# Norm rows loaded once and spread by products with ones, gate tiles ahead of pool and q, early lent homes, first loads on two queues

**Profiler page.** How to read it: one execution, slowest core, us unless ns; L and a number is a source line. 1 busy time by engine, 2 the same in 40 slices (tenths; PEclk the granted TensorE clock), 3 DMA queues, 4 the chain that set the end, 5 groups by cost and what they waited for, 6 DMA issues and landing times.

```text
span 330.9 us, 4615 instructions; the slowest of 8 cores (328.0 to 330.9 us)
## 1 busy us (share of the span) xinstructions
PE 295.8 (89%) x1857; PEld 155.1 (47%) x1857; DVE 143.8 (43%) x344; ACT 114.3 (35%) x241; POOL 47.7 (14%) x71
## 2 busy tenths in 40 slices
PE   0699999999999998999998999999999999677674
PEld 0488888846465444646462422384633333221111
DVE  0667989986988648666461310122101110000001
ACT  1784247078864473404015432232202211000001
POOL 0000000000001889898100000000000000000000
PEclk9999999999999999999999999999999999997999
DMA  7997999689999999999999999999999999999991
GB/s 155 311 309 283 327 343 337 255 235 316 328 352 315 335 332 340 340 344 337 340 343 344 317 301 359 333 337 345 345 335 339 339 339 343 333 332 344 308 328 42
DMA packets 16293, 104.49 MB, mean 316 GB/s; under 512 B 1936, under 2 KB 2448, under 8 KB 4624
## 3 DMA queue, kind: packets, MB, share of 16 engines
q1 hardware_dynamic: 15120, 101.51, 91.9%
q10 hardware_dynamic: 1152, 2.69, 2.5%
HBM read 103.93 MB, written 0.26 MB: 315 GB/s over the span
## 4 chain that ended last, share of the span: by engine, by line
PE 69%; DMA 20%; DVE 5%; ACT 3%; issue 1%; SPq 1%; DVEq 0%; ACTq 0%
PE ps L362 24%; DMA ring<-wall 12%; DMA buf<-wall 7%; PE ps L398 5%; PE ps L401 5%; PE ps L406 4%; PE ps L476 4%; PE ps L355 4%; PE ps L484 2%; PE ps L521 2%; PE ps L830 2%; PE ps L852 2%; PE ps L804 2%; PE ps L837 2%; PE ps L707 1%
## 5 line engine op out<-in xcount | busy, mean ns | idle before, releaser
L398 PE MATMUL ps<-x_hi,w_hi 128*128 128x512 f32 x64 | 26.8, 418 | 11.0 <-ACT w_hi L940 11.0
L362 PE MATMUL ps<-ring,h_last 128*64 128x512 f32 x120 | 29.4, 600 | 0.0
L362 PE MATMUL ps<-ring,buf 128*64 128x512 f32 x88 | 22.1, 624 | 7.0 <-DMA ring<-wall 6.3
L362 PE MATMUL ps<-ring,lhs 128*64 128x512 f32 x120 | 27.0, 595 | 0.4 <-DVE lhs L1564 0.4
L401 PE MATMUL ps<-x_lo,w_hi 128*128 128x512 f32 x64 | 26.1, 408 | 0.0
L932 POOL TENSOR_TENSOR a_conv<-tap_tmp,a_conv 128x256 f32<-128x256 f32 x30 | 22.7, 758 | 2.4
L930 POOL TENSOR_TENSOR tap_tmp<-a_feat,cols 128x256 f32<-128x256 f32 x31 | 20.7, 667 | 3.3 <-DVEq L1366 0.9
L1614 DVE TENSOR_TENSOR lhs<-ps,rows 128x512 f32<-128x512 f32 x1 | 0.7, 693 | 46.6 <-ACT rstd L1187 46.6
L398 PEld LDWEIGHTS ps<-x_hi,w_hi 128*128 128x128 f32 x64 | 12.8, 200 | 14.4 <-ACT w_hi L940 11.6
L1256 DVE SCALAR_TENSOR_TENSOR buf<-buf,cols 128x509 f32<-128x509 f32 (+2 forms) x24 | 18.0, 750 | 0.8
L940 ACT ACTIVATE buf<-ps 128x512 f32<-128x512 f32 (+1 forms) x14 | 7.5, 534 | 27.6 <-PE ps L355 11.1
(11 more groups left out here) (287 smaller groups left out, 489.0 us busy)
## 6 DMA issues: line engine op xcount, KB each, us to landing
ring<-wall SPq DMA_DIRECT2D x64, 1024.0 KB, 23.2
buf<-wall SPq DMA_DIRECT2D x18, 1024.0 KB, 25.6
late_ring<-wall SPq DMA_DIRECT2D x6, 1024.0 KB, 31.4
buf<-x_t SPq DMA_DIRECT2D x4, 512.0 KB, 11.1
ring<-wall SPq DMA_DIRECT2D x4, 512.0 KB, 20.0
mem_buf<-wall SPq DMA_DIRECT2D x2, 1024.0 KB, 9.1
buf<-wall SPq DMA_DIRECT2D x4, 512.0 KB, 26.7
mem_buf<-mem_d ACTq DMA_DIRECT2D x1, 1024.0 KB, 13.9
```

Of the source, the lines that this page charges most:

```text
L362: ins = t.matmul(ps[e * 64:e * 64 + 64, bank, :], left, w[:, e * HALF:(e + 1) * HALF], start=first, stop=last)
L398: t.matmul(ps[:, n % HEADS, :], w, x_hi[:, k, :], start=k == 0, stop=False)
```

**Timings so far.**

| what | before |
|---|---|
| time, median of 3 runs (lowest to highest) | 333.29 us (333.23 to 333.34) |
| profiled execution: time; span of its slowest core, core 5 | 332.79 us; 330.9 us |
| TensorE busy; VectorE; ScalarE; GpSimd (share of the span) | 89%; 43%; 35%; 14% |
| moved by DMA; mean rate over the span | 104.49 MB; 316 GB/s |
| of it queue q1 (SyncE); queue q10 (ScalarE) | 101.51 MB; 2.69 MB |
| longest wait of SyncE's queue for one of the kv products | 13.7 us |

**Task.**

```python
def reference(x, mem, ...):
    x = x + hybrid_mixer(rmsnorm(x, norm_mix), w_in, ...)          # conv, delta rule, gMLP and pool branches
    x = x + memory_cross_attention(rmsnorm(x, norm_xa), mem, norm_mem, xa_wq, xa_wkv, xa_wo)
    x = x + squared_relu_mlp(rmsnorm(x, norm_mlp), mlp_w1, mlp_w2)
    return rmsnorm(x, norm_f)

# of the mixer
z = h @ w_in                                    # conv, q, k, v, dgate, u, vg, pool and four gates of 1024
vg = layernorm(vg, gm_ln_g, gm_ln_b)            # gm_g, gm_b: rows of 512
o = rmsnorm(o, dn_norm_g) * silu(dgate)         # dn_g: a row of 128
merged = sum(sigmoid(gates) * (branches @ w_branch))
return merged @ w_out
```

**Patch.** The host lays the stream out in another order: kv, conv, u_dgate, gate_p, pool_vg, q, gate_c and on as before; TensorE takes the stages in that order, with other PSUM banks and with the delta rule's products at other points. Three buffers (2, 4 and 3) are lent at the very start for one unit each (units 4, 8 and 13), so that 14 places take part before the first unit is used; they are lent again later as before. The rows of gm_g, gm_b and dn_g are loaded to one partition, and spread to 128 by products with a column of ones into PSUM and copied out; the row of norm_f likewise, at w2. The first loads: cols goes on ScalarE's queue, the first weights and x alternate on SyncE's, x is loaded in five parts instead of four, VectorE makes the first `w_hi`, and four products of ones run on TensorE before the first data.

```diff
-SLABS = [("kv", 8), ("conv", 8), ("pool_vg", 8), ("q", 4), ("u_dgate", 8), ("gate_p", 8), ("gate_c", 8),
+SLABS = [("kv", 8), ("conv", 8), ("u_dgate", 8), ("gate_p", 8), ("pool_vg", 8), ("q", 4), ("gate_c", 8),
...
-LENT = [(RING - 1 + end("kv"), RING - 1 + end("kv")),
-        (RING + end("kv"), end("gate_o") - 1),
-        (RING + 1 + end("pool_vg"), end("xk", 4) - 1),
+LENT = [(4, 4), (8, 8), (13, 13),
+        (RING + 3 + end("kv"), end("gate_o") - 1),
+        (RING + 2 + end("gate_p"), end("xk", 4) - 1),
         (RING + 2 + end("gate_c", 4), None),
         (RING + 3 + end("gate_c", 6), None),
         (RING + 3 + end("proj_c", 2), None),
@@ -70,8 +70,11 @@
         (RING + 5 + end("proj_a"), None), (RING + 6 + end("proj_a"), None),
         (RING + 7 + end("proj_a"), None)]
 PLACES = RING + len(LENT)
+
+
+AGAIN = {RING + 7: RING, RING + 6: RING + 1, RING + 9: RING + 2}
...
-X_PARTS = [(0, 2), (2, 4), (4, 6), (6, 8)]
+X_PARTS = [(0, 2), (2, 4), (4, 6), (6, 7), (7, 8)]
...
-GATE_BANK = (0, 1, 0, 0)
+GATE_BANK = (1, 1, 0, 0)
...
-        places = ([ring[:, n, :] for n in range(RING)] + [buf[:, 3, :], mem_buf[:, 1, :], buf[:, 0, :], buf[:, 6, :], buf[:, 4, :]]
+        places = ([ring[:, n, :] for n in range(RING)] + [buf[:, 2, :], buf[:, 4, :], buf[:, 3, :], mem_buf[:, 1, :], buf[:, 0, :], buf[:, 6, :], buf[:, 4, :]]
...
+        row_src, norm_src = buf[0:1, 0, 0:NROWS - 8], h_last[0:1, :, :].rearrange("p k t -> p (k t)")
+        x_sq = buf[:, 0:2, :].rearrange("p a (k t) -> p (a k) t", t=T)
...
-            sp.dma_start(cols[:, :], cols_d).then_inc(s["cols_in"], 16)
             for n, (first, after) in enumerate(X_PARTS):
                 sp.dma_start(xin[:, first:after, :], x_t[:, first:after, :]).then_inc(slice_in[n], 16)
                 if n == 0:
                     sp.dma_start(ring[:, 0, 0:D], wall[0][:, 0:D]).then_inc(part_in, 16)
+                elif n == 1:
                     sp.dma_start(ring[:, 0, D:2 * D], wall[0][:, D:2 * D]).then_inc(raw_in[0], 16)
 
-            lent_free = [(s["sq_sum"], 1), (unit_done, end("kv")), (s["v_t"], HEADS), (s["lv_t"], 2 * HEADS),
+            lent_free = [None, None, None, (unit_done, end("kv")), (s["v_t"], HEADS), (s["lv_t"], 2 * HEADS),
...
-                        pe.wait_ge(s["u_gelu"], 1)
-                        pe.wait_ge(s["dg_silu"], 1)
-                    elif b == 2:
-                        pe.wait_ge(s["sig_ready"], 1)
-                    else:
+                    elif b == 3:
...
-            for part in range(0, KT, 2):
+            pe.wait_ge(s["ones_ready"], 1)
+            for n in range(4):
+                t.matmul(ps[:, 7, :], ones[:, :], ones[:, 0:1].to_broadcast([P, HALF]), start=True, stop=True)
+            pe.wait_ge(s["late_in"], 16)
+            for n in range(3):
+                w = min(HALF, NROWS - 8 - n * HALF)
+                ins = t.matmul(ps[:, 4 + n, 0:w], ones[0:1, :], row_src[:, n * HALF:n * HALF + w], start=True, stop=True)
+            ins.then_inc(s["small_mm"], 1)
+            for ks in (range(0, 4), range(4, 6), range(6, KT)):
                 for n in range(2):
-                    if part == 0:
-                        pe.wait_ge(s["w_hi"], n + 1)
-                    high(n, (part, part + 1))
+                    if ks[0] == 0:
+                        pe.wait_ge(*((s["w_hi"], n) if n else (s["w_hi0"], 1)))
+                    high(n, ks)
...
+            pe.wait_ge(s["row_copied"], 3)
...
-            pe.wait_ge(s["kv_taken"], 8)
-            pool_vg(range(0, 2))
-            with_history(0, a_tok).then_inc(s["branch_tr"], 1)
-            pool_vg(range(2, 5))
-            pool_vg(range(5, KT))
-            value_tokens()
...
-                pe.wait_ge(s["z_copied"], 4)
-                product("u_dgate", 1, own, kts=kts)
+                product("u_dgate", 2, own, kts=kts)
...
+            pe.wait_ge(s["kv_taken"], 8)
+            u_dgate(range(0, 4))
+            pe.wait_ge(s["a_tok"], 1)
+            with_history(0, a_tok).then_inc(s["branch_tr"], 1)
+            u_dgate(range(4, KT))
+            gate_p(list(range(0, KT)))
+            value_tokens()
+            pe.wait_ge(s["u_gelu"], 1)
+            pe.wait_ge(s["dg_silu"], 1)
+            pool_vg(range(0, 4))
+            pool_vg(range(4, KT))
             q_own()
+            level_products(0, 32)
             q_history()
             pool_sums()
-            u_dgate(range(0, KT))
-            gate_p([0, 1, 2])
+            level_corrections(0, 32)
+            gate_c([0, 1])
             pool_weights()
-            gate_p([3, 4])
-            level_products(0, 32)
-            gate_p([5, 6, 7])
-            q_features()
-            level_corrections(0, 32)
-            gate_c([0, 1, 2])
+            gate_c([2])
             quarters_back()
             mix()
             gate_c([3])
             level_products(1, 64)
-            gate_c([4, 5])
+            gate_c([4])
+            q_features()
+            gate_c([5])
             level_corrections(1, 64)
             gate_c([6, 7])
-            q_norms()
...
+            pe.wait_ge(s["rows_in"], 16 * 3)
+            pe.wait_ge(s["relu"], 1)
+            for e in range(2):
+                ins = t.matmul(ps[e * 64:e * 64 + 64, 4, :], ones[0:1, 0:64], norm_src[:, e * HALF:(e + 1) * HALF], start=True, stop=True)
+            ins.then_inc(s["branch_mm"], 1)
...
+            pool.wait_ge(unit_done, 9)
...
-            pool.wait_ge(unit_done, RING + end("kv"))
+            pool.wait_ge(unit_done, 14)
...
+            act.dma_start(row_src, rows_d[8:NROWS].unsqueeze(0)).then_inc(s["late_in"], 16)
+            act.dma_start(cols[:, :], cols_d).then_inc(s["cols_in"], 16)
             act.wait_ge(s["ones_ready"], 1)
             a.activation(soft[:, 15:16], ones[:, 0:1], ACT.Sqrt)
             act.wait_ge(s["cols_in"], 16)
-            x_high(0)
-            x_high(1)
-            high(0)
+            for k in range(0, 4):
+                x_high(k)
             high(1)
-            for k in range(2, KT):
+            for k in range(4, KT):
                 x_high(k)
             act.dma_start(rows[:, 0:8], rows_d[0:8].partition_broadcast(P)).then_inc(s["rows_in"], 16)
+            act.wait_ge(s["small_mm"], NTH["row_mm"])
             for n in range(2):
                 a.activation(x_sq[:, 4 * n:4 * n + 4, :], xin[:, 4 * n:4 * n + 4, :], ACT.Square).then_inc(s["x_squared"], 1)
             high(2)
-            act.dma_start(rows[:, 8:NROWS], rows_d[8:NROWS].partition_broadcast(P)).then_inc(s["late_in"], 16)
+            for n in range(2):
+                copy(rows[:, 8 + n * HALF:8 + (n + 1) * HALF], ps[:, 4 + n, :], "row_copied")
+            copy(rows[:, 8 + D:NROWS], ps[:, 6, 0:NROWS - 8 - D], "row_copied")
...
-            for dst, src in ((resid, x_own), (norm_f, norm_f_d)):
-                act.dma_start(dst, src).then_inc(s["rows_in"], 16)
+            act.dma_start(resid, x_own).then_inc(s["rows_in"], 16)
...
+            act.dma_start(norm_src, norm_f_d.unsqueeze(0)).then_inc(s["rows_in"], 16)
...
+            dve.wait_ge(part_in, 16)
+            v.tensor_copy(w_hi[:, 0, :], ring[:, 0, 0:D]).then_inc(s["w_hi0"], 1)
             dve.wait_ge(s["cols_in"], 16)
             x_low(0)
             x_low(1)
             low(0)
+            x_low(2)
+            x_low(3)
             low(1)
-            for k in range(2, KT):
+            for k in range(4, KT):
...
+            dve.wait_ge(unit_done, 5)
...
-            dve.wait_ge(s["rows_in"], 16 * 3)
+            dve.wait_ge(s["rows_in"], 16 * 2)
...
+            dve.wait_ge(s["branch_mm"], NTH["norm_mm"])
+            done(v.tensor_copy(norm_f, ps[:, 4, :]))
...
-        "norm_f_d": halves(np.repeat(ar(norm_f)[None], OWN, 0)),
+        "norm_f_d": ar(norm_f),
```

More of the change, by code:

```diff
@@ L72 @@
 PLACES = RING + len(LENT)
+AGAIN = {RING + 7: RING, RING + 6: RING + 1, RING + 9: RING + 2}
 PLACE = []
-_order, _filled, _last = list(range(RING)), [0] * PLACES, [None] * PLACES
+_order, _filled, _last = list(range(RING)), [int(n in AGAIN) for n in range(PLACES)], [None] * PLACES
 for _u in range(NU):
@@ L99 @@
 NTH = {}
-for _names in ("ms_mm rstd_mm bd_mm bd_t gam_mm", "pool_sum_mm pool_w_mm mix_mm qsum_mm attn_mm",
+for _names in ("row_mm ms_mm rstd_mm bd_mm bd_t gam_mm", "pool_sum_mm pool_w_mm mix_mm qsum_mm attn_mm norm_mm",
                "a_t q_t c_t a_back a_norm_t o_t"):
@@ L275, in trunk @@
         moments, soft, norm = small[:, 17, :], small[:, 18, :], small[:, 19, :]
-        raw_in = [sem(f"raw_in{n}") for n in range(PLACES)]
+        raw_in = [None if n in AGAIN else sem(f"raw_in{n}") for n in range(PLACES)]
+        for second, first in AGAIN.items():
+            raw_in[second] = raw_in[first]
         part_in = sem("part_in")
@@ L282, in trunk @@
         pool_step = sem("pool_step")
-        names = ("piece_t branch_tr branch_mm small_mm w_hi w_lo x_hi x_lo wbd_ready res_ready res_sq res_sum "
```

(78 more changed lines are left out.)

4 lines of the change are left out of this document (1 added, 3 removed).

**Estimate beforehand.** The stream of weights was taken to set the end: 333.3 us, less 8.2 us (5.7 for the closed hole, 2.5 for fewer bytes), plus 1.8 us of new gaps, gave 326.9 us, with 325.3 to 329.4 us in 8 cases of 10.

**Effect.** The kernel now needs 1.1% less time.

| | before | after |
|---|---|---|
| time, median (lowest to highest) | 333.31 us (333.23 to 333.81), 4 runs | 329.61 us (328.42 to 330.84), 4 runs |
| ratio, 95% interval | | 0.9887 (0.9849 to 0.9924) |
| spans of the eight cores in the profiled execution | 328.0 to 330.9 us, median 329.7 | 324.2 to 327.9 us, median 325.1 |
| moved by DMA | 104.49 MB | 103.66 MB |

A forecast was written before the change was run, and what follows sets the result against it.

The forecast's parts named there:

- the stream sets the end: Chain of waits closes with 33.65 and 24.25 us waiting for weights; earlier stream arrival moves the end, mid-kernel engine work does not.
- the hole at 60 to 75 us closes, 5.7 us: Stream dry during kv products, 1.96 MB missing; three more early homes, 9 us of stream, should close it, gaining 5.7 us.
- 0.85 MB less are 2.5 us less, added to the first term: Rows copied to 128 partitions, 576 and 256 KB, become a few KB: 2.5 us, together with the hole 8.2 us.
- the first term: Closing the dry stretch of the stream at 60 to 75 us, worth 5.7 us at 344 GB/s.
- 1 to 3 us of new gaps come, at units 20 and 28: Stream running ahead meets slow releases of conv and pool_vg; 1 to 3 us lost, 1.8 us in the sum.
- the other way that I had feared: Lent buffers and late pool_vg move the hole to 100 to 125 us, growing 8.2 us or more; about 335 us; slower 0.04.
- the new order lies in stages over which the stream has slack: Added products with ones, copies and new order lie where the stream has slack, so they do not move the end.
- the early products of ones and the changed first loads let kv end earlier: At the start, the early clock and changed first loads help kv to end only a little earlier; no size given.

**Why the prediction was wrong.**

I had forecast 326.9 us (325.3 to 329.4) and measured were 329.61 us: the direction was right, the gain was 3.7 us and not 6.4 us.

**The main cause of the gain** is the two extra places at the start. With the places of before, and the order, the single rows and the first loads all kept as changed, the cores' spans had a median of 331.15 us, against 326.85 us with the extra places and 331.35 us for the kernel before on the same chip: 4.3 of 4.5 us hang on them. The order and the first loads were never taken back alone. **The main cause of the shortfall** is a stop of TensorE at about 120 us, which by way of a halved clock lets the stream of weights stand dry for 3.3 to 5.8 us on three cores of eight; those end at 327.5 to 327.9 us, the other five at 324.2 to 325.1 us. With two long gate slabs put ahead of the place where TensorE stops, and nothing else changed, the time on one chip fell from 332.3 to 329.65 us.

*That the stream sets the end* was right. Before, each core's chain closed with a wait for the weights of the last four products, which ended at 322.3 to 325.1 us. After, five cores closed in this way, at 318.5 to 321.9 us; on the other three, the slowest among them, 12 to 16 products were left after the last long wait and ran at a lowered clock for 4.4 to 5.4 us.

*That the hole at 60 to 75 us closes, 5.7 us,* failed. The hole is the stretch in which the stream of weights stands still because every place is full. I counted three more homes (buffers lent early as places) and 9 us of stream. The kernel before had one such home already, for unit 14, so the gain was two units, about 6 us. And I had not asked what else the change does to the hole. The 576 KB of rows, some 1.7 us of stream, were taken out ahead of it; and the kv products, which free the places, ended later and not earlier. With the places of before and all else as changed the hole measured 7.9 us and not 5; how much of that is the bytes and how much the later kv was not parted. Against that, two units leave a rest. Measured in the profiles of before and after, the stream missed 5.05 us and then 2.35 us in the median of the cores: 2.7 us closed. Nor did the stream of before run dry only once: three of its cores (0, 3 and 7) also missed 1.6 to 2.8 us between 20 and 60 us, where the changed kernel misses at most 0.4 us.

*That 0.85 MB less are 2.5 us less, added to the first term,* failed as a sum. Without the extra places the rows, order and first loads together gave nothing that can be seen (331.15 against 331.35 us). With them, putting the copies back made the hole at 60 to 70 us vanish on nearly all cores while the end came 0.7 us later, measured against before on two chips, or 2.95 us against kernels that lack the second hole; the worth lies in between and is not settled.

*That 1 to 3 us of new gaps come, at units 20 and 28,* missed the places and, on three cores, the size. (Unit 20 also takes the place of unit 6; it is unit 21 that waits for the end of conv.) From 80 to 120 us the DMA share was 0.98 to 1.01 on all cores, so the other way that I had feared, a hole of more than 8 us at 100 to 125 us, did not come either. The gap came at unit 36, which is loaded into the place of unit 23 of gate_c and so waits until that is used; it missed up to 0.8 us on five cores and 3.3, 3.6 and 5.8 us on three. Had all cores ended with the five, the time would be about 1.8 us over 325.1 us, which is 326.9 us; that this is the number forecast is chance, as the terms under it were off both ways.

*That the new order lies in stages over which the stream has slack* is the step that cost the range. It holds for TensorE's work and not for its releases once the stream runs ahead of it. The new order puts the delta rule's level products (64 records of the trace), 64 records of history products of q, 6 of pool sums and the corrections behind one another; a record of 32 x 32 takes 0.02 us. On all eight cores TensorE stopped after the 27th record of the corrections for 1.9 to 2.5 us, with nothing in the profile to wait for. When 48 records were put far ahead in the program, the stop stood exactly 48 records earlier, lasted 0.4 us on six cores and was absent on two; when six were taken out, for the copied rows, it stood six later and lasted 1.2 to 2.5 us. So it is tied to a place in the sequence of instructions. After the stop of 1.9 to 2.5 us the granted clock fell from 1.00 to 0.50, for 4 us on five cores and for some 10 us on three. That agrees with the Trainium skill, "TensorE: Matmul & The Clock Gate", section "What's actually happening", by which the throttled state is the default and activity releases it; how long it lasts differed from core to core here. The kernel before has 4 us of it too in this stretch, on five cores, and lost no DMA time by it; here it was the three cores with 10 us that lost 3.3 us and more. At half clock the fourth slab of gate_c was done at 134.8 instead of 131.1 us, the load that waited for its place was issued that much later, and the DMA was idle meanwhile.

That blocks of instructions are what is waited for is argued, not shown outright: the place moved with the count, and in all eight profiles that have the stop, at each of its 60 occurrences, a packet of 0.02 MB on the instruction queue started 2.0 to 3.5 us before TensorE went on, while the stops themselves lasted 0.26 to 3.55 us. The Trainium skill, "Runtime: NRT & Kernel Launch", section "Instruction fetch mechanics", states blocks of 16 KiB or 256 instructions, fetched while the one before executes, at a cost that is mostly hidden. Size and place agree with this trace; the cost was not hidden here. Why it was 2 us in one place and 0.4 us in another stays open. An estimate with the 256 instructions of that page of the Trainium skill, which are 128 records with their weight loads, puts the preceding boundary 128 records ahead: with the 48 records put in, that is among products of q at 0.11 us a record, and in the changed kernel among those of 0.02 us. With the six records taken out it is still among the fast ones, and the stop was long there too (1.2 to 2.5 us). Perhaps the sequencer asks sooner in time where the records behind the boundary are slow. That was not tried.

The cure points the same way: with two gate slabs (1.94 us of long products) between the sums and the corrections the stop shrank to 0 to 1.9 us, and on one chip the spans' median fell by 1.15 us, and the time was 329.65 us in the median of four runs against 332.04 and 332.59 us of the changed kernel. Some of that may be the luck of the earlier hole, which was 1.3 us narrower in its profile. Nor is the second hole behind every late core: in one execution of the changed kernel two cores ended at 329.9 and 328.1 us with 1.0 and 0.2 us missing in it; what held them back stays open. With the 48 records put ahead, where no stop was longer than 0.49 us, the clock stayed at 1.00 and no core missed over 0.2 us of DMA there. The second hole also needs a stream that is ahead: with two homes fewer the clock fell to 0.67 on a core, and no DMA time was missing.

*That the early products of ones and the changed first loads let kv end earlier* had the wrong sign: the kv products ended at 65.9 us on the slowest core of after and at 65.6 us on that of before, and in the median of the eight cores their last group began 1.1 us later (64.0 against 62.9 us). The clock did rise early (a product took 0.39 us at 11.03 us), but then TensorE waited 1.06 us for VectorE's part of x, and the next products took 0.63 us again.

**What to carry to other kernels.**

When a stream sets the end, do not add the worth of its gaps and of its bytes: bytes taken out ahead of a gap let it begin sooner, and what closed it here were places. Count the homes that are free in time in both kernels, not the lines that the diff adds. And when the stream is made to run ahead, follow the next release that it will wait for, and ask what could make just that release late on a single core of eight; a run of very short products with nothing long between them is one such thing.

**What the runs showed of the hardware that was not expected.**

- A stop of TensorE without any semaphore behind it, 1.9 to 2.5 us long on all eight cores, at the same record, in a stretch of records of 0.02 us; it moved 48 records earlier when 48 were put ahead, and six later when six were taken out.
- The same stop gave 4 us at half clock on five cores and about 10 us on three of one execution; in a second profiled execution one core had the long one. In the first the cores with 4 us ended at 324.2 to 325.1 us and those with 10 us at 327.5 to 327.9 us.
- A DMA share of 1.0 does not mean one rate: from 20 to 40 us the eight cores moved 302 to 327 GB/s in the changed kernel with copied rows and 328 to 338 GB/s with single rows and the gate slabs ahead, at shares of 0.97 to 1.01. The copies alone do not explain it, as three cores of the kernel before moved 346 to 351 GB/s in that stretch with the same copies in it. The cause was not looked for.
